# Mixed expert turns: the next turn's token product behind the second home's light up product

### What does this kernel compute?

```python
D_MODEL = 1024; N_EXPERTS = 32; TOP_K = 2; EXPERT_FF = 512

def hier_moe(h, ...):            # h: tokens x 1024
    ...                          # a router picks 2 of the 32 experts for each token, with weights w
    return routed_experts(h, e_idx, w, w_gate, w_up, w_down)

def expert_block(args):          # the rows of one expert
    xblk, e = args
    return (jax.nn.silu(xblk @ w_gate[e]) * (xblk @ w_up[e])) @ w_down[e]
```

### What does the change do?

One line of `mixed_turn` moves, so it concerns turns 2 to 13 of both layers:

```diff
                     if wide:
                         ins = hidden_small(0)
                     ins.then_inc(r["hT_full"], 1)
-                    turn_tokens(i + 1)
                     for j in range(2):
                         pe.wait_ge(second[j], 16 * nth1)
                     up_small(i, 1, 3)
+                    turn_tokens(i + 1)
                     down(i, 0, last=not wide)
                     if wide:
                         down_small(i, 0)
```

### What did one profiled run look like?

The page is one execution under the profiler, slowest core; times in us unless marked ns, Lnnn a source line. Parts: engine busy times, 40 slices in busy tenths (PEclk is TensorE's granted clock), DMA queues, the critical chain, the costliest instruction groups (busy, mean ns, idle before and its releaser), DMA issues. The chain is left out here.

```text
span 2160.7 us, 31199 instructions
## 1 busy us (share of the span) xinstructions
PE 2014.8 (93%) x12549; PEld 1361.0 (63%) x12549; DVE 856.0 (40%) x1897; ACT 348.2 (16%) x701; POOL 87.5 (4%) x91
## 2 busy tenths in 40 slices
PE   8999999999999999999989889999999997778896
PEld 7888888868888888645544455546557443334443
DVE  3476666324766669633111111232563311111112
ACT  3321111321111140330000000012232000000001
POOL 0000000000000010000000001110000000000100
PEclk9999999999999999999998999999999998889999
DMA  8646667432667676347999999994334899999995
GB/s 303 234 170 247 245 233 279 150 117 83 229 234 271 215 251 206 127 152 279 407 427 427 426 425 422 415 405 154 108 126 156 329 412 425 424 425 426 424 416 208
DMA packets 136455, 616.25 MB, mean 285 GB/s; under 512 B 8117, under 2 KB 15341, under 8 KB 104225
## 3 DMA queue, kind: packets, MB, share of 16 engines
q1 hardware_dynamic: 124912, 584.37, 68.6%
q0 software_dynamic: 9568, 26.35, 3.5%
q10 hardware_dynamic: 1872, 4.08, 0.5%
HBM read 593.97 MB, written 27.79 MB: 288 GB/s over the span
## 5 line engine op out<-in xcount | busy, mean ns | idle before, releaser
L777 PE MATMUL T<-X,ring 128*128 128x256 f32 x1536 | 337.6, 379 | 0.7 <-ACT X L1446 0.7
L777 PEld LDWEIGHTS T<-X,ring 128*128 128x128 f32 x1536 | 291.8, 190 | 40.5 <-issue 1.6
L921 PE MATMUL T<-ring,S 128*64 128x512 f32 x1280 | 283.5, 596 | 7.0 <-DMA ring<-in_exp_w_up 7.0
L936 PE MATMUL T<-ring,S 128*32 128x256 f32 x2048 | 148.9, 451 | 86.3 <-DMA ring<-in_exp_w_up 63.0
L1866 DVE SCALAR_TENSOR_TENSOR S<-ring,cs,S 128x512 f32<-128x512 f32 x336 | 228.6, 746 | 0.0
L921 PEld LDWEIGHTS T<-ring,S 128*64 128x64 f32 x1280 | 89.4, 137 | 172.9 <-issue 169.4
L906 PE MATMUL T<-S 128*128 128x128 f32 x1536 | 177.7, 276 | 0.7 <-DVE S L2026 0.7
L906 PEld LDWEIGHTS T<-S 128*128 128x128 f32 x1536 | 174.2, 192 | 2.5 <-issue 1.6
L785 PE MATMUL T<-S,ring 128*128 128x256 f32 x768 | 174.9, 381 | 0.0
L936 PEld LDWEIGHTS T<-ring,S 128*32 128x32 f32 x2048 | 74.5, 125 | 155.1 <-issue 124.8
L785 PEld LDWEIGHTS T<-S,ring 128*128 128x128 f32 x768 | 145.1, 190 | 29.1 <-DVE S L1894 10.1
(11 more groups left out here) (378 smaller groups left out, 1819.0 us busy)
## 6 DMA issues: line engine op xcount, KB each, us to landing
ring<-in_exp_w_gate SPq DMA_DIRECT2D x62, 2048.0 KB, 19.4
ring<-in_exp_w_up SPq DMA_DIRECT2D x62, 2048.0 KB, 23.9
ring<-in_exp_w_down SPq DMA_DIRECT2D x61, 2048.0 KB, 21.0
ring<-in_ffn_w_up SPq DMA_DIRECT2D x24, 2048.0 KB, 12.8
ring<-in_mod_w SPq DMA_DIRECT2D x24, 2048.0 KB, 7.9
ring<-in_ffn_w_down SPq DMA_DIRECT2D x12, 2048.0 KB, 8.0
y_rows<-zb POOLq DMA_DIRECT2D x4, 3072.0 KB, 26.2
ring<-in_kv_w SPq DMA_DIRECT2D x4, 2048.0 KB, 15.3
```

What stands on the lines that cost most here:

```text
L777: ins = pe.matmul(T[:, m % 2, h * S:(h + 1) * S], w[:, k, m * P:(m + 1) * P], x1[:, k, :], start=(k == 0), stop=(k == KT - 1))
L921: ins = pe.matmul(T[c * B:(c + 1) * B, s, :].rearrange("p (g n) -> p g n", g=2), xgT[:, k, s * B:(s + 1) * B], w[:, :, k * CH + c * 256:k ...
L936: ins = pe.matmul(T[32 * f:32 * f + 32, 1, j * 256:(j + 1) * 256] .rearrange("p (g n) -> p g n", g=2), xgT[:, k, row:row + 32], w[:, :, k, ...
```

### How fast was the old version?

| | |
|---|---|
| median of 3 runs | 2162.32 us (2160.9 to 2163.51) |
| the profiled execution | 2162.51 us, span 2160.7 us |
| PE busy | 2014.8 us (93% of the span) |
| VectorE, ScalarE busy | 856.0 us (40%), 348.2 us (16%) |
| mean granted TensorE clock | 0.976 of full speed |
| mean DMA rate over the span | 285 GB/s |

### What happened to the run time?

New time over old: 1.0025, so close to no change.

The changed kernel takes 2168.89 us (median of 7, 2167.69 to 2169.90), against 2162.32 (median of 7, 2160.34 to 2163.76) for the one before. The ratio is 1.0025, with a 95% interval of 1.0016 to 1.0035 (the two medians alone would give 1.0030). The forecast was 2169.4, slower, with a range of 2162.3 to 2173. The profiled execution after took 2169.67 us with a span of 2167.8, 7.1 more than before.

The account below looks back on a forecast made before the run. The weight stream was taken to bound the mixed turns, so only turn 13 costs: 5.5 us in layer 0 plus 1.6 in layer 1, 7.1 on the profiled 2162.5, which is 0.2 above the median: 2169.4, range 2162.3 to 2173.

Parts of the forecast that it names:

- What bounds the mixed turns: Both layers' mixed turns run at the rate of the weights, 425 and 424 GB/s, 29.6 us for six matrices.
- Light up product, value 0: Starts when B's matrices land, before and after; in the first mixed turn it ends 7.24 us sooner, without gain.
- A's down product and the later issues, cost 0 before turn 13: Home A's down product and SyncE's later issues come later each turn, but the backlog keeps the stream full: cost 0.
- dearer rival: Later issues open gaps in layer 0's four wide turns, 1 us a turn, 3 to 4 us: 2173; chance 0.10.
- VectorE, cost 0: The token copy now precedes B's gated product; home A's down product covers it, else 1.0 us a turn.
- Turn 13 of layer 0: No later landing waits for PE to be early, so the layer's end moves 3.8 to 6.2 us; taken as 5.5.
- The rival of the gathers behind the weights: If gathers stood behind the weights, they would be late only by the stream's loss, 1.9 us, not 6.2; no chance given.
- The slip of the stream in layer 0: B's down matrix of turn 14 is issued 1.2 us ahead where 3.1 are needed: 1.9 us lost, landing at 1413.8.
- The rival "the tail takes most of it up": Later gathers land faster, so PE binds combine: 3.8 us in layer 0, 0 in layer 1, 2166.1; chance 0.20.
- Turn 13 of layer 1: The 3.7 us block covers a 1.37 us wait, all behind is 2.3 later; bounds 0 and 2.3, taken as 1.6.
- The faster rival: In layer 0's first wide turn the moved product covers a wait and keeps PE working: 4.1 us gained, 2158.2; chance 0.08.
- The sum: Turn 13's two terms, 5.5 us in layer 0 and 1.6 in layer 1, give 7.1 us.

Follow-up runs that it names:

- doubled block: The changed kernel with the token product done twice in turn 13 of both layers, behind the light up product: 2179.05 us, ratio 1.0073 to the kernel before.
- the profile with both products at the full clock: The changed kernel with idle matmuls on zeros in layer 1, ahead of turn 13's light up product and the last up product: 2168.03 us, ratio 1.0022.
- the kernel with turn 13 alone: The kernel before, with the token product moved behind the light up product in turn 13 of both layers only: 2171.79 us, ratio 1.0038.

### Why was the prediction right, point by point?

**What bounds the mixed turns: right, shown.** The stream ran at 424 GB/s with the change, and at 424 with 30 us more PE work in layer 1, up to turn 13.

**Light up product, value 0: right.** It starts when B's matrices land, in layer 0's narrow turns 4 to 9 some 0.3 to 0.5 us sooner than before, most of which is the 0.28 by which the whole layer began sooner. In the first mixed turn, where PE had no wait, it comes 7.4 us sooner, as the prediction said, and the landings from 1090 to 1290 us come at most 0.8 us sooner for it.

**A's down product and the later issues, cost 0 before turn 13: right, shown** by the new order in turns 2 to 7 (1.0003) against turns 8 to 13 (1.0026). The dearer rival, gaps in layer 0's wide turns, is out: 424 GB/s over 1050 to 1390 us. Behind turn 13 the later issues did open a gap, see below.

**VectorE, cost 0: right by the trace.** Ahead of B's turned hidden values (L956) PE shows no idle time in any row after. It wasn't tried by itself.

**Turn 13 of layer 0: mechanism right, size too large.** By the prediction's own signs this term failed in the profile: it named combine no later than 3.8 us behind its old time, and it came 2.3 behind; it named the light up product of turn 13 clearly before 1380, and it came at 1378.83. The bounds of 3.8 to 6.2 us were too high as well. The term said 5.5, "near the upper end: the gathers follow their issue, but the last of them meet less traffic". The profiles show 2.3 to 2.6, the run with this layer alone 3.7 (2 to 5.6). Three sizes were off. The lateness of PE was 5.03 and not 6.17, because the light up product of turn 13 started at 1378.83 and not at 1380.0: the landing came a little sooner. Store to gather took 10.27 us and not 11.53. Gather to scaled pair took 13.80 and not 15.32. The third goes with the traffic of the weights, as the term argued. In all fourteen profiles of layer 0 it depends on how long behind the first gather the last weight matrix landed: 13.6 to 14.3 us where that was 7.3 to 8.0 us (eight kernels; the changed one with 7.4 and the doubled block with 8.0), 14.8 at 9.1, 15.3 at 9.7 (three kernels, the one before among them) and 16.4 at 11.4 (the two whose late turn does its token product last). Layer 1 shows the same, from 14.4 us at 8.7 to 17.7 at 13.6. No run varied the traffic by itself. The second is not chance either: it is 10.0 to 10.3 us in the eight kernels whose stores went out from 1428.0 on, and 11.5 to 12.1 in the four whose stores went out from 1422.9 to 1424.4. The whole difference between before and after lies in the landing of the last store, 8.7 us instead of 10.0. Why that is so stays open.

**The rival of the gathers behind the weights** is out. The prediction said that no row of before tells this apart, since the stream ended while the gathers ran. One does. The last weight matrix was issued at 1422.20, ahead of the first gather (1434.59), and landed at 1444.3. Between 1435 and 1440 us GpSimd's queue (q0) moved 0.64 MB beside the 1.34 MB of the weights' queue (q1). DMA view of the kernel before over this window (packets, MB, share of 16 engines):

```profile
q1 hardware_dynamic: 176, 1.34, 64.5%
q0 software_dynamic: 168, 0.64, 33.5%
```

The Trainium skill's rule ("DMA: Bandwidth & Descriptors", Queues, rings and completion order), that the DMA engines take turns between queues, agrees with that. The doubled block tells nothing here: its gathers came 8.0 us later than in the changed kernel, but its last weight matrix landed 8.6 us later too.

**The slip of the stream in layer 0: size off, without effect on the end.** The term said 1.9 us lost at B's down matrix of turn 14, which would land at 1413.8. It landed at 1413.95, 2.0 us later than before, but the agreement is partly luck. It was issued 1.4 us ahead of the landing before it, as the sum had it, and landed 7.9 us behind that one, where 5.0 were needed before: 3.0 lost. Together with the slower landings just ahead of it, the stream went from 2.5 us sooner than before (turn 14's gate matrix for home B at 1393.80 against 1396.26) to 2.0 us later. This is the gap in the window of 1395 to 1410 us. PE was later still: the last up matrix landed at 1434.09 and its product started at 1435.36.

**The rival "the tail takes most of it up"** came closer than its chance of 0.20 says: of the 5.0 us of PE's lateness in layer 0 the profile lost 2.4 to 2.8 on the way to combine. Its first reason, that the later gathers land faster, holds. Its second, that combine would then be bound by PE, doesn't: PE's last down product ends at 1450.8, and combine starts at 1452.3, still right behind the scaled pair (1452.15).

**Turn 13 of layer 1: size not settled.** The term said 1.6. The profile says 3.3, the run with this layer alone 0.2 (-1.7 to 2.2), the profile with both products at the full clock 0.0. What the sum left out is the clock. It took the last products at the lengths of one execution, though a product behind a wait of 2.4 us may run at either level of the clock. It also left out that the later issues delay the last landings, which it held fixed (waits of 2.05 and 2.54 that "take up the 2.3"): in the profile the wait of 2.54 us was still there, 2.41, because the last up matrix was 2.9 us later in the layer too.

**The faster rival** is out. In the first wide turn of layer 0 the wait of 2.38 us and the slow down product are gone after, as it said, and PE reached turn 13 with a wait of 0.44 us to spare. The landings came about 1 us sooner from there on (B's up matrix of turn 13 at 1378.7 against 1379.9) and not 4, and the end came later all the same.

**The sum** of 7.1 stands against 5.4 by the ratio (3.5 to 7.6) and 6.6 by the medians of the first session. Layer 0 was too high and layer 1 plus the clock too low in the profile, so the good end figure owes something to luck: two errors cancel, and 1.5 of the profile's 7.1 us lie outside both layers. The sum of the two layers alone (3.9) is under the whole (5.4), each with some 2 us of uncertainty; I can't tell whether something is missing there.

### What carries over to other kernels?

Where a stream of weights sets the pace, a block of work could here stand on either side of the wait for a landing, and cost nothing that could be measured, as long as a later landing was waited for. Look for the last one: from there on each block that was done ahead is now done behind, and goes to the end, less the waits that are left. Look also at what is issued behind the block: here the last down matrices came late into a stream that had no backlog left. A window that ends one turn too early doesn't show it. An experiment that changes the order in some turns has a seam where two blocks fall between two landings; put it where PE has a wait to spend.

### What did the runs show of the hardware?

A product behind a wait of some 2.4 us may run in part at the lower level of the clock in one kernel's profile and at the full one in another's. The last up product of layer 1, behind a wait of 2.1 to 2.6 us, took 7.09 us in four kernels and 8.78 or 8.79 in seven. With 8 or 9 matmuls on zeros in that wait, it took 7.09 in all three kernels that had them, with a wait of 0.3 to 0.5 us left. Ahead of the changed kernel's light up product of layer 1's turn 13, the granted clock was 1.00 during the wait of 2.4 us and 0.68 over the product behind it, so there the wait itself showed nothing. A longer wait does show it: in the kernel with turn 13 alone PE waited 6.16 us at that place, and over the last 3.1 us of it, with PE idle, the granted clock was 0.50.

```profile
2070.60:2073.70 3.10, 0.00 (x0) 0.02 (x1) 0.00 (x0) 0.00 (x0) 0.00 (x0) 0.50 1.00 414
```

Weights and gathers run at the same time on the DMA engines (64.5% and 33.5% of them from 1435 to 1440 us before). The fewer weights are still to land behind the first gather, the sooner the gathers land (13.6 us to the second scaled pair at 7.3 us of overlap, 16.4 at 11.4). The stores of 128 KB landed in 8.7 us instead of 10.0 when they were issued 5 us later, which isn't explained.
